# A two-layer retention and differential-attention decoder on eight cores: when the output is stored, when norms are summed, and when the first weights are loaded

**Profiler page.** The page is one execution under the profiler, slowest core; times in us unless marked ns, Lnnn a source line. Parts: engine busy times, 40 slices in busy tenths (PEclk is TensorE's granted clock), DMA queues, the critical chain, the costliest instruction groups (busy, mean ns, idle before and its releaser), DMA issues.

```text
span 2382.7 us, 31999 instructions; the slowest of 8 cores (2347.5 to 2382.7 us)
## 1 busy us (share of the span) xinstructions
PE 2071.8 (87%) x10472; PEld 895.4 (38%) x10680; DVE 1172.4 (49%) x1433; ACT 1103.5 (46%) x1512; POOL 662.4 (28%) x586
## 2 busy tenths in 40 slices
PE   4799999999879999999559999989675999999991
PEld 1344444444324434444223333333232444444440
DVE  4644444542367714982383333433234775179603
ACT  3344344453345533443145666777644454345420
POOL 2411111212233302541301222233334333045303
PEclk9888899999989999999779999999997999999995
DMA  9143231341244542473402111111323345324434
GB/s 242 49 72 76 54 76 45 80 80 36 71 62 78 80 76 41 77 158 61 95 36 54 37 46 46 46 54 37 72 80 93 67 80 90 70 43 75 77 64 141
DMA packets 56750, 173.65 MB, mean 73 GB/s; under 512 B 4112, under 2 KB 4496, under 8 KB 55312
## 3 DMA queue, kind: packets, MB, share of 16 engines
q0 software_dynamic: 25440, 94.51, 24.1%
q1 hardware_dynamic: 31152, 77.08, 10.1%
HBM read 249.17 MB, written 16.91 MB: 112 GB/s over the span
## 4 chain that ended last, share of the span: by engine, by line
PE 71%; DVE 9%; issue 6%; DMA 6%; ACT 4%; POOL 2%; DVEq 0%; POOLq 0%; ACTq 0%; another core or an unknown queue 0%; SPq 0%
PE psum L883 20%; PE psum L890 12%; PE psum L1284 6%; PE psum L630 5%; PE psum L364 5%; PE psum L348 4%; PE psum L356 4%; PE psum L1526 4%; PE psum L1490 2%; DVE hbf L1003 2%; PE psum L1515 2%; DMA wd<-w_down 1%; PE psum L397 1%; PE psum L845 1%; DMA xs<-x_spill 1%
## 5 line engine op out<-in xcount | busy, mean ns | idle before, releaser
L883 PE MATMUL psum<-xnh,wu 128*128 128x512 bf16 x2759 | 611.0, 380 | 12.4 <-DVE xnh L994 3.7
L883 PEld LDWEIGHTS psum<-xnh,wu 128*128 128x128 bf16 x2816 | 275.3, 98 | 347.4 <-issue 21.1
L890 PE MATMUL psum<-mT,wd 128*128 128x512 bf16 x1380 | 316.1, 383 | 3.0 <-DMA wd<-w_down 1.4
L828 POOL TENSOR_TENSOR mT<-sgf,acc 128x1024 bf16<-128x1024 bf16 x88 | 193.0, 2193 | 375.5 <-DVE acc L1043 375.5
L1576 ACT ACTIVATE pT<-psum 128x1024 bf16<-128x1024 f32 (+1 forms) x288 | 263.9, 970 | 66.4 <-PE psum L1490 66.1
L1040 DVE SCALAR_TENSOR_TENSOR acc<-psum,small,acc 128x1023 f32<-128x1023 f32 x176 | 225.8, 1283 | 80.6 <-ACT acc L956 70.8
L956 ACT ACTIVATE acc<-psum,small 128x1022 f32<-128x1022 f32 (+1 forms) x176 | 209.3, 1201 | 82.8 <-PE psum L883 57.4
L1043 DVE SCALAR_TENSOR_TENSOR acc<-psum,small,acc 128x1022 f32<-128x1022 f32 x176 | 225.5, 1281 | 19.5 <-DVE acc L1040 1.4
L890 PEld LDWEIGHTS psum<-mT,wd 128*128 128x128 bf16 x1408 | 138.3, 98 | 171.5 <-issue 10.3
L1003 DVE TENSOR_TENSOR hbf<-hbf,rstd_p 128x512 f32<-128x512 f32 x64 | 56.2, 915 | 209.2 <-ACT rstd_p L987 209.2
L971 ACT ACTIVATE hbf<-psum,small 128x512 f32<-128x512 f32 x64 | 44.0, 687 | 236.6 <-PE psum L890 232.8
(11 more groups left out here) (160 smaller groups left out, 2557.5 us busy)
## 6 DMA issues: line engine op xcount, KB each, us to landing
wu<-w_up POOLq DMA_DIRECT2D x88, 512.0 KB, 5.5
wd<-w_down POOLq DMA_DIRECT2D x32, 704.0 KB, 6.6
rzb<-z_rows SPq DMA_DIRECT2D x32, 512.0 KB, 3.6
ktab_sb<-ktab SPq DMA_DIRECT2D x16, 512.0 KB, 3.7
qtab_sb<-qtab SPq DMA_DIRECT2D x16, 512.0 KB, 3.8
xs<-xT SPq DMA_DIRECT2D x4, 2048.0 KB, 9.9
x_spill<-x SPq DMA_DIRECT2D x4, 2048.0 KB, 12.6
xs<-x_spill SPq DMA_DIRECT2D x4, 2048.0 KB, 9.9
```

What stands on the lines that cost most here:

```text
L828: pool.tensor_tensor(out=self.mT[:, fc, :], in0=self.sgf[fc % 2], in1=self.acc[fc % 2][1], op=ALU.mult).then_inc(*self.m.inc((hf, fc)))
L883: m = pe.matmul(PS(bb + rr), lhsT=self.wu[ws][:, kc, j * 128:(j + 1) * 128], rhs=self.xnh[:, kc, rr * 512:(rr + 1) * 512], start=(kc == 0) ...
L890: m = pe.matmul(PS(self.dbank(i)), lhsT=self.wd[dc % 2][:, k, :], rhs=self.mT[:, k, rr * 512:(rr + 1) * 512], start=(k == 0), stop=(k == 21))
```

**Starting point.**

| | before |
|---|---|
| time, median of 3 runs | 2365.42 us (2364.45 to 2366.52) |
| time of the profiled execution | 2384.26 us |
| its span (slowest core, core 2) | 2382.7 us |
| spans of the eight cores | 2347.5 to 2382.7 us |
| mean granted clock, cores | 0.942 to 0.956 |
| TensorE busy (matmuls) | 2071.8 us, 87% |
| VectorE, ScalarE, GpSimd busy | 1172.4, 1103.5, 662.4 us |
| last of 40 slices: TensorE, VectorE, ScalarE, DMA | 1, 3, 0, 8 tenths |
| memory read, written | 249.17 MB, 16.91 MB |

**Reference program.**

```python
def rms_norm(x, g=None):                       # x * rsqrt(mean(x^2) + eps) * g
...
x = x + rms_norm(retention(rms_norm(x, a_norm_pre), a_w_in, a_w_out), a_norm_post)
x = x + rms_norm(conv_ffn(rms_norm(x, ffn_norm_pre[0]), w_up0, conv0, w_down0), ffn_norm_post[0])
kv = rms_norm(x, kv_norm) @ w_kv               # keys and values, computed once
h = diff_attention(rms_norm(x, b_norm_pre), k_sh, v_sh, b_w_q, b_lambda, b_subln, b_w_out, lambda_init)
x = x + rms_norm(h, b_norm_post)
x = x + rms_norm(conv_ffn(rms_norm(x, ffn_norm_pre[1]), w_up1, conv1, w_down1), ffn_norm_post[1])

def diff_attention(...):                       # 8 heads, two softmax maps of width 64 each
    a = p[:, :, 0] - lam * p[:, :, 1]
    o = einsum('bhqk,bkhe->bqhe', a, v_sh)
    o = rms_norm(o, subln_g) * (1.0 - lambda_init)
    return o.reshape(B, S, H * 2 * d) @ w_out

def conv_ffn(xn, w_up, conv_w, conv_b, w_down):
    hc = causal_depthwise_conv3(xn @ w_up, conv_w, conv_b)
    g, u = jnp.split(hc, 2, axis=-1)
    return (jax.nn.silu(g) * u) @ w_down
```

**Change tried.** Four edits. The output is stored range by range as each is complete, and the last range in four pieces of two chunks. In attention the sum of a unit's squares comes six pairs after its last pair at the earliest, not four. In both projections the sum of the squares of a range's last chunk comes after the first group of the next range; only the last range keeps its place. The first head's second weight, and so the two loads behind it on that queue, are issued only when the second half of x's first range is in.

```diff
         load_wqk(0)
+        pool.wait_ge(e_x0["b"].sem, e_x0["b"]["in"])
         load_wqk(1)
         load_wvg(0)
         turn(0)
...
                 m.then_inc(*self.mm.inc((r, dc)))
-                if dc > 0:
-                    self.pe_stat(pe, r, dc - 1)
-            self.pe_stat(pe, r, 7)
+                if i > 0:
+                    self.pe_stat(pe, (i - 1) // 8, (i - 1) % 8)
+            if r == 3:
+                self.pe_stat(pe, 3, 7)
...
-    LAG, D_ROW, D_MUL, D_ADD, D_NORM = 0, 1, 3, 4, 4
+    LAG, D_ROW, D_MUL, D_ADD, D_NORM = 0, 1, 3, 4, 6
...
-    e_out = dma_ev("out_stored", RNG)
+    e_out = dma_ev("out_stored", [(r, 0) for r in RNG[:3]] + [(3, c) for c in range(0, 8, 2)])
 
     def out_sp(sp):
-        F1.end(sp)
-        for r in RNG:
-            sp.dma_start(out=outT_v[:, :, r * 512:(r + 1) * 512], in_=xr[r]).then_inc(*e_out.inc(r))
+        for r in RNG[:3]:
+            F1.x_done(sp, r)
+            sp.dma_start(out=outT_v[:, :, r * 512:(r + 1) * 512], in_=xr[r]).then_inc(*e_out.inc((r, 0)))
+        for c in range(0, 8, 2):
+            for k in (c, c + 1):
+                if k % 3 == 2:
+                    sp.wait_ge(F1.xd.sem, F1.xd[3, k])
+                else:
+                    sp.wait_ge(F1.xp.sem, F1.xp[3, k])
+            sp.dma_start(out=outT_v[:, c:c + 2, 1536:2048], in_=xr[3][:, c:c + 2, :]).then_inc(*e_out.inc((3, c)))
         sp.wait_ge(e_out.sem, e_out.total)
```

**After the run.** Run time went down by 0.98%.

The changed kernel takes 0.9902 of the time before, with a 95% interval of 0.9885 to 0.9918: about 2342.2 us by that ratio from 2365.42, so 23 us less (19 to 27). In some executions the cores of one die run at a lower clock and take longer: the ratios and times here leave such runs out, and as cores 2 and 3 of the profiled execution before took 528 us up to the first projection, where the other six took 499.4 to 500.9, its stages are read as medians over the eight cores.

What follows compares the result with a forecast made beforehand. TensorE was taken to bound most of the span but not its tail, where the store stands alone. Minus 21 (end), minus 8 (attention), plus 1 each (two projections, start) gave minus 26 us: 2339 us, range 2328 to 2351.

Steps and rivals of the forecast that it cites:

- the largest term: At the kernel's tail: storing ranges early moves the end from 2382.7 to near 2361.5 us, minus 21 us.
- The end: Store's tail: the last 4 MB, at the old rate from 2347, need 12.5 us; end near 2361.5, minus 21 us.
- the way to the other side: Early stores and late first weights collide with loads, TensorE starves, its clock falls: about 2372 us; chance of slower 0.02.
- Attention: Norm waits of 25.8 us in attention shrink, but part returns as waits for masks or evictions: minus 8 us.
- The projections: First projection: 5.0 us of waits go, later root and eviction bring others, plus 1 us; second projection: plus 1 us.
- The second projection: In the second projection the reload of the residual sets the period: plus 1 us.
- The start: At the start x's second half lands sooner, but range 1 and the gate's weights land no earlier: plus 1 us.

**Why the prediction was right in sum, and which of its terms were not.**

**Main cause.** The kernel takes 0.9902 of its time before (23 us less of 2365.42) because two stretches in which TensorE stood still are gone: the output's store behind all computing, and the norm sum's wait in attention. With the store alone put back at the end the ratio is 0.9965, with the norm sum alone put back at four pairs it is 0.9981; the two other edits brought nothing: the one in the projections costs 5.4 and 1.8 us in its stages, and the one on the first weights is worth nothing that can be measured (0.9904 without it). The forecast of 26 us less was 3 us from the measured difference, partly by luck: attention was taken too small, the projections and the early stores too cheap, and the largest term came near by a reckoning that does not describe the new end.

**The end.** Forecast: 21 us less, from 4 MB left to store once the third range is complete, at the rate of the old store. Measured: the end of the span behind the start of the last addition fell from 26.3 to 7.5 us, 18.8 us. That the store leaves the tail holds, and the size is near. What the forecast had wrong is what bounds the new end: it let the rate of the last 4 MB set it, 12.5 us from 2347, which gives 2359.5 and not the 2361.5 that it names; no row has the 2 us more. The transfer engines were at a share of 0.45 while they waited for the last pieces, the last piece landed 2.8 us after its issue at 2335.6, and they stood still for the last 3.4 us. The span ends when GpSimd's closing `DRAIN` does, 6.05 us behind its last addition in both kernels; the old store hid it. What that instruction waits for isn't shown, and no run ends GpSimd's work sooner.

The Trainium skill, page "Perfetto Trace Analysis", section "DMA Optimizations", says that splitting a transfer may let part of it start sooner, and the whole end sooner when the engines are otherwise idle. For the start this trace agrees, with the last range's four pieces issued over 9.0 us while VectorE and GpSimd still worked on the rest; no run stores that range whole, so what the splitting by itself is worth isn't shown.

**The early stores beside the loads.** The forecast named this collision only as the way to the other side and gave it nothing in the sum. It cost 3.5 us: the two stores of 2 MB that start near 2150 us fill the transfer engines (a share of 1.04), TensorE waits 3.65 us for up weights on core 0, and the last feed-forward takes 486.7 us and not 483.2. With the same stores held until the up weights are in, it took 483.3 us with the end unchanged at 7.5 us. So the collision is shown, and the edit's net worth is about 15 us: the kernel with the store at the end shows 0.0063 of 2365 us.

**Attention.** Forecast: 8 us less of the 25.8 us of waits, because GpSimd and VectorE still stand in order behind the row sums' way to memory and back. The direction and the return as other waits hold (for masks 0.9 to 6.7 us, for the bank shared with the norm 11.9 to 17.0 us), but the term was too small: the stage lost 14.2 us, and got them back (467.2 us) with the norm sum alone put back. What was missing is the clock. By medians over the cores, TensorE's idle time in the stage fell by 9.1 us, from 51.2 to 42.1, near the 8 us of the forecast, and its busy time fell from 417.3 to 409.8 us for the same matmuls, as the mean granted clock rose from 0.97 to 0.99. With the norm sum put back both returned, to 51.0 and 417.1 us. A wait counted by its length alone leaves out the slow matmuls behind it.

**The projections.** Forecast: plus 1 us in each, as the wait for the last squares goes but the root (the range's scale, taken from the summed squares) comes late. The mechanism holds and the size doesn't: 5.4 us and 1.7 us. In the first projection the sum came one group of 3.5 us later; the next range's first eviction needs the old range normed and added, since both share one buffer, and TensorE ran two groups ahead and then waited 2.2 us where it had waited 1.2. Its idle time rose from 3.7 to 6.6 us, and, again left out, its busy time from 117.5 to 119.6 us: behind 12 of the 24 such waits on the eight cores the clock fell, in one case to a mean of 0.71 over 5 us. With the sum taken after half a group, the stage took 118.8 us, idle 1.4 us, clock full. The forecast could have seen this: from the sum of a range's last squares to the end of the next range's first squares the kernel before takes about 5.7 us (530.8 to 536.5 us on core 0). A sum 3.5 us behind the range's end then leaves those squares ready at 9.2 us, an estimate, and TensorE, with two groups computed, is there at about 7.2 us. The Trainium skill, page "TensorE: Matmul & The Clock Gate", section "What's actually happening", says that a gate passes the clock at half or full rate by how busy the engine has been; the trace agrees, with 16 matmuls in 5.06 us behind the wait and in 3.62 us ahead of it.

**The second projection.** Forecast: plus 1 us, since the reload of the residual sets its period. Measured: plus 1.7 us, and with the sum back at the range's end 81.0 us and not 82.8. On core 0 TensorE's waits for squares went from 15.6 us in 7 waits, the longest 4.5, to 16.6 us in 4, the longest 5.8. Whether the reload sets the period wasn't tested.

**The start.** Forecast: plus 1 us, since the first range comes sooner but the second, which sets the second unit, no sooner. The first range did come 4.7 us sooner, the second 3.9 us later, and the second unit began 3.1 us later (1.3 to 2.5 us in the other kernels with this edit); 1.1 us of it was left at the first projection, less than the cores differ there (498.9 to 504.2 us). The reason holds, and the retention stage takes up most of it: without the edit the kernel took 0.9904 of the time before, against 0.9902.

**What to carry to other kernels.**

A store behind the last operation is worth much of its length, here 18.8 of 25 us, until something else ends last, here GpSimd's closing instruction. Look at what each early store meets: held until the up weights are in, the same stores cost the last feed-forward nothing that shows. When a consumer is moved later to spare a wait, follow what its result releases, above all through a single buffer, and try half the distance: here a whole group on cost 5.4 us of the first projection and half a group on brought 2.4. The half group and the held stores weren't run together. Count a wait of TensorE with the slower matmuls behind it.

**What the runs showed of the hardware.**

Of 24 waits of 2.2 us two groups into a range, 12 were followed by 5 us at a mean granted clock of 0.66 or 0.67 and 12 by 5 us at 1.00; the 24 waits of 1.2 to 1.3 us between ranges in the kernel before all left it at 1.00 (first projection, before 121.2 us, after 126.6). In attention 9.1 us less of idle time gave 7.5 us less of busy time for the same matmuls. Two stores of 2 MB beside the loads of weights took the transfer engines' share from 0.33 to 1.04 at 246 GB/s, and a load of weights came so late that TensorE waited 3.65 us. GpSimd's closing `DRAIN` took 8.3 us and ended 6.05 us behind its last addition on every core of all eight kernels, and ends the span once the store is out of its way; a last piece of 0.5 MB landed 2.8 us after its issue.
